# Order of scores, transposes and values in layer B's attention, and where the bias matmuls stand

## The diff under test

The steps of layer B's window units change from values, transposes, scores to values, scores, transposes. The bias matmuls become a step of their own, `BI`, which also waits for `ps_s` to be free; for W01 and W02 it stands in front of the values of the step. The instructions are the same.

```diff
 P bm0 | HS bq3 | TR M0 | SC Ms
-P bm1 | GT bm0 | IV Ms | TR M1 | SC W00
-P bq4 | IV W00 | GT bm1 | PV M0 | TR Ms | SC W10
-P bq5 | HS bq4 | IV W10 | PV M1 | TR W00 | SC W01
-P bg0 | HS bq5 | IV W01 | PV Ms | TR W10 | SC W11 | QS W
+P bm1 | GT bm0 | IV Ms | BI W00 | SC W00 | TR M1
+P bq4 | IV W00 | GT bm1 | PV M0 | SC W10 | TR Ms
+P bq5 | HS bq4 | IV W10 | BI W01 | PV M1 | SC W01 | TR W00
+P bg0 | HS bq5 | IV W01 | PV Ms | SC W11 | TR W10 | QS W
 P bg1 | QX W | GT bg0 | IV W11 | GB 3
-P bg2 | QN W | BQ Ws | GT bg1 | PV W00 | TR W01 | SC W02
-P bg3 | IV W02 | GT bg2 | PV W10 | TR W11 | SC W12
-P bg4 | IV W12 | GT bg3 | PV W01 | TR W02 | SC Ws | GB 0
+P bg2 | QN W | BQ Ws | GT bg1 | BI W02 | PV W00 | SC W02 | TR W01
+P bg3 | IV W02 | GT bg2 | PV W10 | SC W12 | TR W11
+P bg4 | IV W12 | GT bg3 | PV W01 | SC Ws | TR W02 | GB 0
...
+            def missing_bias(name):
+
+                S.wait_free(pe, name)
+                bias = missing[:, :].rearrange("p (c n) -> p c n", c=1).to_broadcast([P, 2, BLK])
+                for par in range(2):
+                    mm(ps_s[:, par, :].rearrange("p (c n) -> p c n", c=2)[:, :, 0:BLK], ident16[:, :], bias, start=True, stop=False,
+                       skip_group_check=True)
+
             def scores(name):
                 S.wait_free(pe, name)
...
-                if first:
-
-                    bias = missing[:, :].rearrange("p (c n) -> p c n", c=1).to_broadcast([P, 2, BLK])
-                    for par in range(2):
-                        mm(ps_s[:, par, :].rearrange("p (c n) -> p c n", c=2)[:, :, 0:BLK], ident16[:, :], bias, start=True, stop=False,
-                           skip_group_check=True)
...
+                elif kind == "BI":
+                    pe.wait_ge(consts_in, 3)
+                    missing_bias(name)
                 elif kind == "SC":
-                    if name == "W00":
-                        pe.wait_ge(consts_in, 3)
                     scores(name)
```

## The program it belongs to

```python
def swa_banded(q, k, v, sinks):
    nb = S // BLOCK                              # BLOCK = WINDOW = 128
    kk, vv = band(k), band(v)                    # previous block + own block; zeros before the first
    s = jnp.einsum('bnqhgd,bnkhd->bnhgqk', qb, kk) * HEAD_DIM ** -0.5
    mask = (diff >= 0) & (diff < WINDOW) & (blk + kpos[None, None, :] >= 0)
    p = sink_softmax(s, mask[None, :, None, None], sinks)
    o = jnp.einsum('bnhgqk,bnkhd->bnqhgd', p, vv)
...
ys = o * jax.nn.silu(gq)
ym = memory_branch(qm, gm, mem_q_norm[li], mem_k[li], mem_v[li])
x = x + jnp.concatenate([ys, ym], axis=-1) @ w_out_b[j]
```

## Where the time went without the edit

| | |
|---|---|
| device time, median of 3 (lowest to highest) | 304.43 us (303.24 to 304.85) |
| profiled execution: device time, span of its slowest core (3) | 302.63 us, 300.8 us |
| spans of the 8 cores | 290.2, 290.8, 299.7, 300.8, 292.2, 290.8, 288.6, 292.1 us |
| granted clock of core 3, of core 7 | 0.925, 0.981 |
| PE busy, slowest core | 296.6 us (99%) |
| VectorE, ScalarE, GpSimd busy | 190.2, 153.2, 91.8 us |
| slab projections on PE (L632 into ps_z) | 112.1 + 88.0 us busy |
| slab copy on ScalarE (L932), mean of one | 1056 ns |
| PE busy on core 7 from 210 to 262 us, clock there | 52.0 of 52.0 us, 1.00 |

### One profiled run, no edit

The page is one execution under the profiler, slowest core; times in us unless marked ns, Lnnn a source line. Parts: engine busy times, 40 slices in busy tenths (PEclk is TensorE's granted clock), DMA queues, the critical chain, the costliest instruction groups (busy, mean ns, idle before and its releaser), DMA issues.

```text
span 300.8 us, 5130 instructions; the slowest of 8 cores (288.6 to 300.8 us)
## 1 busy us (share of the span) xinstructions
PE 296.6 (99%) x1923; PEld 273.9 (91%) x1923; DVE 190.2 (63%) x378; ACT 153.2 (51%) x327; POOL 91.8 (31%) x99
## 2 busy tenths in 40 slices
PE   8999999999999999999999999999999999999996
PEld 8899889989988997769999999999998898899996
DVE  2669666566759556574545535846767998875641
ACT  3688473364634263244352453657847567763420
POOL 0000344447892010000221305415990562121000
PEclk9988898988999889999888887999999999999988
DMA  6999994851224622214243330264243223242391
GB/s 197 208 290 285 302 303 154 272 166 70 70 73 139 200 81 70 84 59 138 79 135 98 111 115 27 75 202 143 90 133 132 70 73 139 72 139 73 112 277 48
DMA packets 14824, 41.39 MB, mean 138 GB/s; under 512 B 2856, under 2 KB 4656, under 8 KB 14672
## 3 DMA queue, kind: packets, MB, share of 16 engines
q1 hardware_dynamic: 14800, 41.07, 44.7%
HBM read 38.57 MB, written 2.75 MB: 137 GB/s over the span
## 4 chain that ended last, share of the span: by engine, by line
PE 94%; DMA 3%; SPq 1%; DVE 0%; ACT 0%; issue 0%
PE ps_z L632 65%; PE ps_s L597 8%; PE ps_s L777 4%; PE ps_v L833 4%; DMA x_sb<-first 3%; PE ps_h L632 2%; PE ps_t L800 2%; PE ps_t L796 1%; PE ps_t L839 1%; PE ps_t L695 1%; PE ps_h L695 1%; PE ps_s L839 1%; PE ps_v L677 1%; SPq L503 1%; PE ps_v L814 1%; PE ps_s L750 1%
## 5 line engine op out<-in xcount | busy, mean ns | idle before, releaser
L632 PE MATMUL ps_z<-split_a_sb,slabs_sb 128*128 128x392 f32 (+2 forms) x600 | 112.1, 349 | 0.4 <-DVE split_a_sb L1193 0.4
L632 PEld LDWEIGHTS ps_z<-split_a_sb,slabs_sb 128*128 128x128 f32 x600 | 106.5, 208 | 3.6 <-issue 2.3
L632 PE MATMUL ps_z<-split_b_sb,slabs_sb 128*128 128x264 f32 (+1 forms) x576 | 88.0, 313 | 0.0
L632 PEld LDWEIGHTS ps_z<-split_b_sb,slabs_sb 128*128 128x128 f32 x576 | 84.7, 195 | 2.4 <-issue 2.3
L1183 DVE TENSOR_TENSOR slabs_sb<-raw_sb,slabs_sb 128x1024 fp32r<-128x1024 f32 x49 | 60.8, 1240 | 30.4 <-ACT slabs_sb L932 30.2
L932 ACT ACTIVATE slabs_sb<-raw_sb 128x1024 fp32r<-128x1024 f32 x49 | 51.6, 1056 | 17.6 <-PE ps_z L632 10.8
L597 PE MATMUL ps_s<-slabs_sb,split_b_sb 128*128 128x512 f32 x96 | 24.4, 406 | 0.0
L940 ACT ACTIVATE split_a_sb<-x_sb 128x408 fp32r<-128x408 f32 (+1 forms) x16 | 9.7, 627 | 25.4 <-DVE x_sb L1432 22.1
L1010 ACT ACTIVATE turned_sb<-gate_sb 128x392 f32<-128x392 f32 (+1 forms) x16 | 7.7, 480 | 28.5 <-DVE gate_sb L1259 28.5
L597 PEld LDWEIGHTS ps_s<-slabs_sb,split_b_sb 128*128 128x128 f32 x96 | 18.1, 195 | 3.5
L1432 DVE TENSOR_TENSOR x_sb<-ps_z,x_sb 128x392 f32<-128x392 f32 (+1 forms) x15 | 7.6, 504 | 16.8 <-PE ps_z L632 16.8
(11 more groups left out here) (207 smaller groups left out, 389.4 us busy)
## 6 DMA issues: line engine op xcount, KB each, us to landing
raw_sb<-w SPq DMA_DIRECT2D x56, 512.0 KB, 3.4
raw_sb<-first SPq DMA_DIRECT2D x6, 256.0 KB, 7.4
x_sb<-first SPq DMA_DIRECT2D x3, 408.0 KB, 9.7
y<-x_sb SPq DMA_DIRECT2D x8, 132.0 KB
gate_sb<-memx SPq DMA_DIRECT2D x4, 256.0 KB, 11.8
attn_sb<-mem_rows SPq DMA_DIRECT2D x1, 1024.0 KB, 10.0
mixw_sb<-mix SPq DMA_DIRECT2D x1, 896.0 KB, 4.4
raw_sb<-first SPq DMA_DIRECT2D x1, 512.0 KB, 10.7
```

The lines of the kernel that those rows point to most:

```text
L632: last = mm(bank[:, 0:n], slabs[:, s % SPLIT_SLOTS, ws, kc, :], src[:, xs, kc, col:col + n], start=(i == 0 and ws + xs == 0), stop=(i == K ...
```

## Timing with the edit

New time over old: 1.0186, so slower.

| | before | changed |
|---|---|---|
| device time, median (lowest to highest) of 4 | 303.84 us (302.82 to 304.85) | 309.49 us (309.22 to 310.53) |
| ratio, with 95% interval | | 1.0186 (1.010 to 1.027) |
| span of core 3, the slowest in both profiled executions; its granted clock | 300.8 us, 0.925 | 307.6 us, 0.931 |
| device time of the profiled execution | 302.63 us | 309.40 us |
| PE busy on core 3 | 296.6 us (99%) | 295.6 us (96%) |

A forecast was written before the change was run, and what follows sets the result against it. Layer B's PE was taken to have no gap, so piece lengths and added waits set the time: +1.1 us wait - 0.5 us saved = +0.6, 304.4 + 0.6 = 305.0 us, range 302.8 to 306.7.

The forecast's parts named there:

- stand behind ScalarE's copy of M1's transposes: Layer B, ScalarE: W00's exponentials follow that copy (1.02 us) and a slab copy, so W10's last exponential comes no earlier.
- the other units should have room: Layer B, units other than W01: no added bias wait, as the next bias stands behind two projections in a row.
- TensorE's pieces get 0.5 us shorter: Layer B: projections give back 0.20, transposes pay 0.2 where they paid 0.12; some 0.1 saved in each of about five steps.
- The bias matmuls of W01, now ahead of the values, wait 1.1 us for `ps_s`: Layer B, before M1's values: bias waits for W10's last exponential, ending at 228.46 us; about 1.1 us of idle PE added.
- The strongest way to slower: Layer B: delayed transposes push ScalarE's exponentials; scores of W10 and W12 each wait about 0.7 us; 306.4 us; slower 0.22.

## Afterwards

### Why the prediction was wrong

Forecast was 305.0 us, no difference that counts; measured were 309.49 us against 303.84, 1.86% more. Nearly all of it lies in one stretch of layer B, from the scores of unit Ms to the last half slab in `ps_h`: 58.90 us before, 64.42 after, with 5.87 us of idle TensorE in it where there was none. (A unit is one piece of the attention: M0 and M1 attend to the memory, W00 to W12 to the window, Ms and Ws are those of the sample.)

The main cause: every engine walks the one table of steps, so exchanging scores and transposes also made ScalarE take the exponentials of the next unit before it copies the transposes of the last. The copies then stand behind ScalarE's wait for VectorE (3.53 us ahead of the exponentials of W11), and GpSimd's product with the mask of earlier keys (1.3 us), which follows each copy, comes late and at a bad time. With that order alone undone in the changed kernel the stretch fell from 64.42 to 61.15 us, 3.27 of the 5.52 us. With that order alone put into the kernel before, it grew from 58.90 to 65.37 us and the time by 2.46%, though in part by waits for the copies themselves, which the changed kernel does not have.

The step that failed is the sentence that W00's exponentials "stand behind ScalarE's copy of M1's transposes", with the copy "now later by bias and scores". That takes ScalarE's order as unchanged. In the trace of the changed kernel the exponentials ended with the one at 229.67 us and the copy followed at 230.11. The same order was taken for granted where it says that "the other units should have room" and so puts their waits at nothing, its second error. Five waits of TensorE came, of 0.65, 1.60, 1.25, 1.17 and 1.21 us, and it had one.

Point by point:

- **TensorE's pieces get 0.5 us shorter, above all since a slab projection no longer stands behind scores with their 64-row tiles.** The sum held. The stretch without its idle time was 58.90 us before and 58.33 to 58.55 in the changed kernel and five variants of it, all with scores ahead of transposes, 0.35 to 0.57 less. The parts were off: the projection gave back the 0.20 (2.90 us for 3.10), and the transposes took 0.59 us behind scores, as behind values, not the 0.67 assumed. That would give 0.2 us in each step, where about 0.1 was assumed. From one unit's values to the next it was 0.19 us in one step (5.78 before, 5.59 with copies first, late bias and the small product), and 0.09 and 0.08 in two others (5.99 to 5.90, 5.42 to 5.34), so that the total came out close is in part luck. The Trainium skill, in "TensorEngine Tiling (Array Packing)", Tiling Modes, Key Properties, says that a change of tiling mode drains the TensorE; the traces agree, with 0.12 us on transposes and 0.20 on projections.
- **The bias matmuls of W01, now ahead of the values, wait 1.1 us for `ps_s`.** Near only for the order that the prediction assumed: with ScalarE's copies put first again they waited 1.31 us. In the changed kernel it was 0.65, since the exponentials no longer stood behind a copy. Moving the bias behind the values gave back 0.90 us with the copies first.
- **No other waits.** This would have failed even with ScalarE's order kept. With copies first and the bias behind the values the stretch was still 60.25 us, 1.35 above before, with waits of 0.32, 0.56 and 0.55 us before scores. The later transposes put GpSimd's product onto VectorE's work on SBUF: a 128x4 operation took 1.03 us beside it where it takes 0.16. With the product cut to 4 columns of 512 those waits were gone and the stretch was 58.62 us.
- **The strongest way to slower** that the prediction named was delayed transposes and waits of about 0.7 us before the scores of W10 and W12, 306.4 us in all. The wait before W12 came (1.25 us), that before W10 did not, and the largest, 1.60 us, came by a path that it did not have: the copy held GpSimd, that held the power for the sample queries, VectorE waited 3.00 us for it and the PE for VectorE. With that power ahead of the product the wait was gone and the stretch 1.69 us shorter.

The causes do not add up: ScalarE's order alone costs 6.47 us, TensorE's order with ScalarE's kept 2.25, both together 5.52. In the changed kernel the product cut to 4 columns of 512 removed 4.35 of the 5.52 us with all orders left as they were. And going back to copies first and the bias behind the values is worth 4.17 us with the whole product and 1.45 with the small one. So the late order of ScalarE hurts mostly through the work on GpSimd that hangs on its copies. Even with the product small the scores of W12 waited 1.06 us. There VectorE had waited 1.76 us for the power that stands behind the late copy's product in GpSimd's queue; that this is the whole of that wait was not tried.

### What to carry to other kernels

Where several engines walk one table of steps, an exchange of two steps is an exchange on every engine that has work in both; list what each engine does for each of the two before any time is added up. Do not put a copy that is ready behind a wait in the same engine's queue, above all when a third engine hangs on it. When a transfer of work in time is priced, ask also what the follower's follower will run beside: here 1.3 us of GpSimd's work was free beside VectorE's reads of PSUM and cost up to 1.1 us beside its work on SBUF.

### What the runs showed of the hardware

- A small VectorE operation with two inputs in SBUF (128x4, 0.16 us alone) took 1.11, 1.03, 0.89 and 0.64 us when it began during GpSimd's 1.30 us product; a 128x264 one took 1.51 us for 0.42. It is mutual: where VectorE's operation on SBUF had begun first, the product took 1.71 us. VectorE's maxima, which read PSUM, took 0.69 us beside the same product. The Trainium skill, in "SBUF — State Buffer", "SBUF: two separate sides", says that GpSimd's operations and those of VectorE with two SBUF inputs (where GpSimd's reads SBUF) share a port pair, that the pair is an exclusive lock and no split of bandwidth, and that the one that starts first has it for the whole instruction; the traces agree, down to the end of the 1.11 us operation at 232.67 us, with the product ending at 232.65.
